# A decoder layer on eight cores: sums of squares taken during the projections, and attention on separate PSUM banks

### What is the reference?

```python
h = rms_norm(x, norm_mix_pre[i])
z = h @ w_in[i]
q, k, v, u, g_attn, g_pool = jnp.split(z, split_points, axis=-1)
y_attn = sliding_window_attention(q, k, v, attn_sinks[i]) @ w_branch_attn[i]
y_pool = multiscale_pool(u, w_pool[i], pool_scale[i]) @ w_branch_pool[i]
merged = jax.nn.sigmoid(g_attn) * y_attn + jax.nn.sigmoid(g_pool) * y_pool
x = x + rms_norm(merged @ w_out[i], norm_mix_post[i])
h = rms_norm(x, norm_ffn_pre[i])
up = causal_depthwise_conv(h @ w_up[i], conv_w[i], conv_b[i])
gate, val = jnp.split(up, 2, axis=-1)
x = x + rms_norm((jax.nn.gelu(gate, approximate=True) * val) @ w_down[i], norm_ffn_post[i])
ple_gate = jax.nn.sigmoid(rms_norm(x, norm_ple_gate[i]) @ w_ple_gate[i])
x = x + rms_norm(ple_gate * (p[i] @ w_ple[i]), norm_ple_post[i])
```

### Which lines change?

The norm's sum of squares no longer goes through 64 matmuls. ScalarE writes each chunk's square in float32 to a single buffer, VectorE adds it to an accumulator that shares its memory with `rstd_b`, and two float32 matmuls with ones sum over the partitions at the end. Behind three projections of each pass (`w_out`, `w_down`, `w_ple`) squares and adds are issued at the end of each group of four tiles; the two norms that stand before a projection loop over all 32 chunks in the new form. In attention the scores get the banks 0 to 3, values 4, sums 5, and the small halo products 6 and 7, with a dependency record for each bank. The input stage gets a third buffer, and the staging tile of `p` shares the square buffer.

```diff
-        sqt = [sb(f"sqt{i}", [128, NE], BF16) for i in range(2)]
+        sqf = [sb("sqf0", [128, NE], F32)]
+        ssq_acc = rstd_b
+        ones32 = sb("ones32", [128, 128], F32)
+        pstage = sqf[0][:, 0:256]
+        bankB = [Buf(f"bank{i}") for i in range(8)]
...
         def fm_rstd(Rt, RB):
-            ai = next_acc()
+            ssq_begin()
             for c in range(NCH):
-                q = c % 2
-                O("act", "activation", [RB[c]], [sqtB[q]], out=sqt[q][:], in_=Rt[:, c, :], func=AF.Square)
-                for h in range(2):
-                    O("pe", "matmul", [sqtB[q], constB], [accB[ai]], partial=True,
-                      out=acc[ai][:, h, 0:HN], lhsT=ones_f[:], rhs=sqt[q][:, h * HN:(h + 1) * HN],
-                      start=(c == 0), stop=(c == NCH - 1))
...
+                ssq_add(Rt, RB, c)
+            rstd_from_ssq()
...
+        def ssq_begin():
+            O("dve", "memset", [], [ssqB], ap=ssq_acc[:], constant=0.0)
+
+        def ssq_add(Rt, RB, f):
+            q = 0
+            O("act", "activation", [RB[f]], [sqfB[q]], out=sqf[q][:], in_=Rt[:, f, :], func=AF.Square)
+            O("dve", "tensor_tensor", [sqfB[q], ssqB], [ssqB], out=ssq_acc[:], in0=ssq_acc[:], in1=sqf[q][:],
+              op=ALU.add)
+
+        def rstd_from_ssq():
+            ai = next_acc()
+            for h in range(2):
+                O("pe", "matmul", [ssqB, constB], [accB[ai]], partial=True, out=acc[ai][:, h, 0:HN],
+                  lhsT=ones32[:], rhs=ssq_acc[:, h * HN:(h + 1) * HN], start=True, stop=True)
+            O("dve", "tensor_scalar", [accB[ai]], [rstdB], out=split2(rstd_b[:]), in0=acc[ai][:, 0:2, 0:HN],
+              scalar1=1.0 / D, scalar2=EPS, op0=ALU.mult, op1=ALU.add)
+            O("act", "activation", [rstdB], [rstdB], out=rstd_b[:], in_=rstd_b[:], func=AF.Sqrt)
+            O("dve", "reciprocal", [rstdB], [rstdB], out=rstd_b[:], in_=rstd_b[:])
...
         def evac_copy(Rt, RB, full):
             def f_(f, fi, ai):
...
+                return lambda: ssq_add(Rt, RB, f)
...
-            xsl = [xs_m, xs_m2]
+            xsl = [xs_m, xs_m2, xs_m3]
...
                 def att_S(fi, j=j):
-                    aS = [next_acc(), next_acc()]
-                    aO = next_acc()
-                    aD = next_acc()
...
-                                O("pe", "matmul", [kpB[j * 2 + s_], qB[fi]], [accB[aS[s_]]], partial=True,
-                                  out=acc[aS[s_]][:, reg // 512, reg % 512:reg % 512 + 128],
+                                O("pe", "matmul", [kpB[j * 2 + s_], qB[fi]], [bankB[bk]], partial=True,
+                                  out=acc[s_][:, reg // 512, reg % 512:reg % 512 + 128],
...
-                            O("pe", "matmul", [kpB[j * 2 + s_], qB[fi]], [accB[aO]], partial=True,
-                              out=acc[aO][:, 1, o0:o0 + 2], lhsT=kp[:, w * 128:(w + 1) * 128],
+                            O("pe", "matmul", [kpB[j * 2 + s_], qB[fi]], [bankB[6]], partial=True,
+                              out=acc[3][:, 0, o0:o0 + 2], lhsT=kp[:, w * 128:(w + 1) * 128],
...
-                    for (ao, kind) in ((aO, "v"), (aD, "d")):
+                    for (hb, e0, kind) in ((0, 0, "v"), (1, 8, "d")):
...
-                                    O("pe", "matmul", rb + [EB[par * 2 + s_]], [accB[ao]], partial=True,
-                                      out=acc[ao][:, 0, b * 128:(b + 1) * 128], lhsT=lt,
+                                    O("pe", "matmul", rb + [EB[par * 2 + s_]], [bankB[4 + hb]], partial=True,
+                                      out=acc[2][:, hb, b * 128:(b + 1) * 128], lhsT=lt,
...
                 def att_all(att_S=att_S, att_PV=att_PV):
+                    inherit(bankB, accB)
                     att_S(0)
                     for fi in range(4):
                         if fi + 1 < 4:
                             att_S(fi + 1)
                         att_PV(fi)
+                    inherit(accB, bankB)
...
+            ssq_begin()
             proj_fm(w_out, NCH, 0, NCH, lambda k, h: merged[:, k, h * HN:(h + 1) * HN], lambda k: [mgB[k]],
                     [HN, HN], evac_copy(R1, R1B, True))
-            post_scale(R1, R1B, 1)
+            post_scale_fused(R1, R1B, 1)
...
                 def evac_ple(f, fi, ai, fg=fg):
...
+                    return lambda: ssq_add(R3, R3B, cm)
```

More of the change, by code:

```diff
@@ L208, in build_nc @@
         ones_s = sb("ones_s", [128, 2, 128], BF16)
-        ones_f = sb("ones_f", [128, 128], BF16)
         rstd_b = sb("rstd_b", [128, NE], F32)
-        sqt = [sb(f"sqt{i}", [128, NE], BF16) for i in range(2)]
+        sqf = [sb("sqf0", [128, NE], F32)]
+        sqfB = [Buf("sqf0")]
+        ssq_acc = rstd_b
+        ones32 = sb("ones32", [128, 128], F32)
+        sq_i = [0]
         stat = sb("stat", [128, 16], F32)
-        pstage = sb("pstage", [128, 256], F32)
         pT = sb("pT", [128, 2, TP], BF16)
@@ L217, in build_nc @@
         rstdB = Buf("rstd_b")
-        sqtB = [Buf("sqt0"), Buf("sqt1")]
+        ssqB = rstdB
+        pstage = sqf[0][:, 0:256]
         statB = Buf("stat")
-        pstageB = Buf("pstage")
+        pstageB = sqfB[0]
         pTB = Buf("pT")
@@ L276, in build_nc @@
         xs_m2 = abytes(O_MG, 16384, F32)
+        xs_m3 = abytes(O_KP, 16384, F32)
+        kvtmpB = Buf("kvtmp")
         g0b = abytes(O_AT + 8192, 16384, F32)
@@ L336, in build_nc @@
         ALLB = (h0B + kpB + vpB + atB + poB + mgB + R1B + R2B + R3B + aB + h1B + h2B +
-                [spB, mgtmpB, ffB, xrB, ostB] + TMPB + xsrB + ostB2 + upcB)
+                [spB, mgtmpB, ffB, xrB, ostB, kvtmpB] + TMPB + xsrB + ostB2 + upcB)
         def dbg(name, ap, shape, dt, bufs):
@@ L360, in build_nc @@
         O("act", "activation", [constB], [constB], out=esink[:], in_=esink[:], func=AF.Exp)
-        O("dve", "memset", [], [constB], partial=True, ap=ones_f[:], constant=1.0)
+        O("dve", "memset", [], [constB], partial=True, ap=ones32[:], constant=1.0)
         O("dve", "memset", [], [constB], partial=True, ap=ones_s[:].rearrange("p a b -> p (a b)"), constant=0.0)
@@ L505, in rhs_h0e, with post_scale_fused @@
             return h0[:, k, 254 + h * HN:254 + (h + 1) * HN]
+        def ssq_begin():
[14 more added lines that the diff above has]
+            O("dve", "reciprocal", [rstdB], [rstdB], out=rstd_b[:], in_=rstd_b[:])
+        def post_scale_fused(Rt, RB, gidx):
+            rstd_from_ssq()
+            for c in range(NCH):
+                O("dve", "scalar_tensor_tensor", [rstdB, constB], [RB[c]], out=Rt[:, c, :], in0=Rt[:, c, :],
+                  scalar=gains[:, gidx, c:c + 1], in1=rstd_b[:], op0=ALU.mult, op1=ALU.mult)
         def evac_copy(Rt, RB, full):
@@ L527, in run_pass @@
             chk("const")
-            xsl = [xs_m, xs_m2]
-            xsB = [spB, mgtmpB]
+            xsl = [xs_m, xs_m2, xs_m3]
+            xsB = [spB, mgtmpB, kvtmpB]
+            inherit([kvtmpB], kpB + vpB)
             O("sp", "dma_start", [], [atB[1]], dma="cst4", out=g0b, in_=g0b_d)
             for t in range(6):
-                xq = xsl[t % 2]
-                xb = xsB[t % 2]
-                O("sp", "dma_start", [], [xb], dma=f"xs{t % 2}", out=xq, in_=x_rows(ps, t))
+                xq = xsl[t % 3]
+                xb = xsB[t % 3]
+                O("sp", "dma_start", [], [xb], dma=f"xs{t % 3}", out=xq, in_=x_rows(ps, t))
                 O("act", "activation", [xb], [statB, atB[0]], partial=True, out=sqjunk, in_=xq, func=AF.Square,
@@ L560, in run_pass @@
             dbg("h0", h0[:].rearrange("p c n -> p (c n)"), [128, NCH * NH], BF16, h0B)
+            inherit(kpB + vpB, [kvtmpB])
             O("pool", "memset", [], [mgtmpB], ap=wk_flat, constant=0.0)
@@ L624, in run_pass @@
                 proj_fm(w_in, NCH, g * 512, 4, rhs_h0e, lambda k: [h0B[k]], [HN, HN], evac_q)
-                st_ = {}
                 def att_S(fi, j=j):
                     par = fi % 2
-                    aS = [next_acc(), next_acc()]
-                    aO = next_acc()
-                    aD = next_acc()
-                    st_[fi] = (aO, aD)
                     for s_ in range(2):
@@ L638, in att_S @@
                                 reg = (b * 2 + w) * 128
-                                O("pe", "matmul", [kpB[j * 2 + s_], qB[fi]], [accB[aS[s_]]], partial=True,
-                                  out=acc[aS[s_]][:, reg // 512, reg % 512:reg % 512 + 128],
+                                bk = 2 * s_ + reg // 512
+                                O("pe", "matmul", [kpB[j * 2 + s_], qB[fi]], [bankB[bk]], partial=True,
+                                  out=acc[s_][:, reg // 512, reg % 512:reg % 512 + 128],
                                   lhsT=kp[:, kt * 128:(kt + 1) * 128],
@@ L643, in att_S @@
                         for w in range(2):
-                            o0 = 256 + s_ * 8 + w * 2
-                            O("pe", "matmul", [kpB[j * 2 + s_], qB[fi]], [accB[aO]], partial=True,
```

(32 more changed lines are left out.)

### What did one profiled run look like?

The page is one execution under the profiler, slowest core; times in us unless marked ns, Lnnn a source line. Parts: engine busy times, 40 slices in busy tenths (PEclk is TensorE's granted clock), DMA queues, the critical chain, the costliest instruction groups (busy, mean ns, idle before and its releaser), DMA issues.

```text
span 8473.4 us, 165746 instructions; the slowest of 8 cores (8450.2 to 8473.4 us)
## 1 busy us (share of the span) xinstructions
PE 7391.2 (87%) x63056; PEld 6155.3 (73%) x63056; DVE 2570.3 (30%) x3576; ACT 3521.8 (42%) x4095; POOL 26.2 (0%) x136
## 2 busy tenths in 40 slices
PE   4667999979999999987756679999799999999777
PEld 3555888858888888865535558888588888888655
DVE  2233222243333331223323332222333333311233
ACT  2222333336666653333322223333466666533333
POOL 0000000000000000000000000000000000000000
PEclk8778999979999999988877789999899999999888
DMA  3335888879999989967533358888688888899675
GB/s 103 112 113 179 283 281 281 284 222 290 292 291 289 290 273 302 301 210 227 180 109 107 120 185 284 277 283 281 225 286 289 292 289 290 276 300 301 209 229 177
DMA packets 1049167, 2036.84 MB, mean 240 GB/s; under 512 B 93632, under 2 KB 119488, under 8 KB 1041472
## 3 DMA queue, kind: packets, MB, share of 16 engines
q1 hardware_dynamic: 1048384, 2026.24, 74.2%
HBM read 1992.38 MB, written 33.62 MB: 239 GB/s over the span
## 4 chain that ended last, share of the span: by engine, by line
PE 82%; DVE 8%; ACT 4%; DMA 3%; issue 3%; DVEq 0%; POOL 0%; ACTq 0%; SPq 0%; POOLq 0%
PE acc L126 82%; DVE sb_arena L126 7%; ACT sb_arena L126 2%; DMA sb_stg<-w_up 1%; ACT sb_sqt L126 1%; DMA sb_arena<-scr 1%; DMA sb_arena<-xh 1%; DMA out<-sb_arena 0%; DVE sb_rstd_b L126 0%; ACT sb_wbf L126 0%; DMA sb_arena<-invc 0%; DVEq L125 0%; ACT L126 0%; DMA sb_stg<-w_in 0%; ACT sb_sgple L126 0%
## 5 line engine op out<-in xcount | busy, mean ns | idle before, releaser
L126 PE MATMUL acc<-sb_arena,sb_wbf 128*128 128x258 bf16 (+3 forms) x57856 | 6624.1, 276 | 266.9 <-ACT sb_arena L126 115.2
L126 PEld LDWEIGHTS acc<-sb_arena,sb_wbf 128*128 128x128 bf16 x57856 | 5634.2, 98 | 1255.0 <-issue 358.4
L126 ACT ACTIVATE sb_wbf<-sb_stg 128x1024 bf16<-128x1024 f32 (+1 forms) x2536 | 2640.8, 1046 | 3755.6 <-PE acc L126 3071.9
L126 DVE CAST sb_wbf<-sb_stg 128x1024 bf16<-128x1024 f32 x1128 | 781.4, 694 | 3033.9 <-PE acc L126 2571.3
L126 ACT ACTIVATE sb_arena<-acc 128x516 f32<-128x516 f32 (+9 forms) x884 | 480.3, 610 | 766.8 <-PE acc L126 617.0
L126 DVE TENSOR_SCALAR sb_arena<-sb_arena,sb_convp 128x512 f32<-128x512 f32 x344 | 186.7, 543 | 1610.0 <-ACT sb_arena L126 1610.0
L126 PE MATMUL acc<-sb_arena 128*128 128x384 bf16 (+3 forms) x2688 | 341.0, 295 | 267.3 <-DVE sb_arena L126 136.5
L126 DVE SCALAR_TENSOR_TENSOR sb_arena<-sb_arena,sb_convp 128x512 f32<-128x512 f32 x688 | 517.1, 752 | 71.9 <-DVE sb_arena L126 0.5
L126 PEld LDWEIGHTS acc<-sb_arena 128*128 128x128 bf16 x2688 | 249.0, 114 | 358.6 <-issue 290.0
L126 PE MATMUL acc<-sb_ident,sb_arena 128*128 128x128 f32 x960 | 160.2, 343 | 327.0 <-DVE sb_arena L126 309.4
L126 PEld LDWEIGHTS acc<-sb_ident,sb_arena 128*128 128x128 f32 x960 | 150.0, 183 | 337.6 <-issue 337.4
(11 more groups left out here) (32 smaller groups left out, 570.5 us busy)
## 6 DMA issues: line engine op xcount, KB each, us to landing
sb_stg<-w_up SPq DMA_DIRECT2D x1344, 512.0 KB, 5.2
sb_stg<-w_in SPq DMA_DIRECT2D x784, 512.0 KB, 5.1
sb_stg<-w_down SPq DMA_DIRECT2D x688, 512.0 KB, 5.2
sb_stg<-w_out SPq DMA_DIRECT2D x256, 512.0 KB, 5.3
sb_stg<-w_pg SPq DMA_DIRECT2D x256, 512.0 KB, 5.2
sb_stg<-w_ba SPq DMA_DIRECT2D x128, 512.0 KB, 5.3
sb_stg<-w_bp SPq DMA_DIRECT2D x128, 512.0 KB, 5.2
sb_arena<-xh SPq DMA_DIRECT2D x22, 2048.0 KB, 10.0
```

What stands on the lines that cost most here:

```text
L126: inst = getattr(engine, fn[0])(**fn[1])
```

### How long did it take before?

| what | value |
|---|---|
| timed, median of 2 runs | 9202.75 us (9074.61 and 9330.9) |
| the profiled execution's own time | 8474.97 us |
| its span on the slowest core | 8473.4 us (all cores 8450.2 to 8473.4) |
| mean granted TensorE clock, of full speed | 0.924 to 0.927 |
| TensorE matmuls busy | 7391.2 us, 87% |
| ScalarE busy | 3521.8 us, 42% |
| VectorE busy | 2570.3 us, 30% |
| weight and activation DMA, share of 16 engines | 74.2% |
| chain that ended last | PE 82%, DVE 8%, ACT 4%, DMA 3%, issue 3% |

### What happened to the run time?

The edit cost 1.7% of the run time.

The kernel became slower: the ratio to the kernel before is 1.0171, with a 95% interval of 1.0138 to 1.0204. It takes 8621 to 8682 us, the kernel before 8485 to 8568. The profiled execution has a span of 8632.2 us, 158.8 us more than before, so the two traces can be compared directly.

A forecast was written before the change was run, and what follows sets the result against it. TensorE was taken to bound the kernel, busy for 87% of the span. The terms, -96 + 90 - 80 + 105 = +19 us, were read as no change: 9215 us, range 9030 to 9380.

The forecast's parts named there:

- ends of projection groups: Four squares and adds ahead of the next slab casts: about 2.5 us of stall in each of 42 inner groups, 105 us.
- four unfused norms: The four norms before a projection keep the full loop in the new form: 45 us for 22.5, 90 us lost.
- six fused norms: Only the last four squares and adds stay behind the projection; each keeps about 6 us, saves about 16: 96 us saved.
- attention banks: Separate banks end the score matmuls' wait for the division: a head pair from 12.4 to about 9.2 us, about 80 us saved.
- step of one chunk: New norm loop with one square buffer: square 0.64, add 0.58 and two handovers about 0.2 us in turn, 1.42 us.
- the way to a slower kernel: Late casts also delay the next weight loads: each inner group loses 8 us, then 9450 us; over 2% slower given 0.09.
- third input buffer: Input stage: claimed to give nothing, as no later load is on the start's chain.

### Why was the prediction wrong?

The prediction was no change, with a sum of +19 us. The kernel is 1.7% slower, and the profiled span grew by 158.8 us. The main cause is the new form of the sum of squares in the four norms that are not fused and stand before a projection. With the old loop put back in these four alone, and all else of the change kept, the kernel took 0.9994 of the time of the kernel before (0.9976 to 1.0012), against 1.0171 with the whole change. Its term is the largest and the one missed by most, 75 of the 141 us between the sum predicted and the sum measured below. The second cause is about as large: the squares and adds at the ends of projection groups hold up the weight casts. With the same instructions spread over the next group the one timing was 8487.53 us, 1.7% below the changed kernel. The fused norms and the attention save as much as one of the two costs, so undoing either brings the kernel back to where it was. Taken from the first pass and doubled, the terms are:

| term | predicted | measured |
|---|---|---|
| four unfused norms | +90 us | +165 us (2 x (32.1 + 50.6), against the run with the old loop) |
| ends of projection groups | +105 us | +155 us (2 x 77.3), 116 of it TensorE standing still, 39 its lower clock |
| six fused norms | -96 us | about -88 us (what is left of the stretches behind the three projections) |
| attention banks | -80 us | -72 us (run alone) |
| sum | +19 us | +160 us |

- **The unfused norms were mis-sized, in two steps.** The prediction took each old loop as 22.5 us of bare time in all four. That was read at a fused norm and holds before the up-projection. Before the gate the old sums ran beside the loads of the residual, and only 3.7 us of them stayed bare, in the kernel before and in the run with the old loop. In the new form the adds stand on VectorE behind the last residual add, so the whole new loop of 52 us is bare. This is a matter of where the adds stand among VectorE's in-order instructions and not of the single buffer: with two square buffers the stretch before the gate was still 22.9 us longer than with the old loop. No run put the adds between the residual adds, so that this would hide them is not shown. Counting the bare time right adds 2 x (22.5 - 3.7) = 38 us to the term.
- **The step of one chunk was 1.65 us and not 1.42,** which adds 0.23 x 128 = 29 us more; with the 38 us these are 67 of the 75 us by which the term was too small. The prediction took a quarter of an add over four chunks (2.31 us, so 0.58) for the add over one; it takes 0.69 us. It allowed 0.2 us for two handovers; VectorE was idle 0.95 us between adds, 0.64 of them the square, so the handovers take 0.31. A second buffer brought the pace to 0.82 us a chunk and shortened each of these norms by 28 us. The Trainium skill, "VectorE: DVE Perf Modes", section "The TRN2 errata — SBUF-src ops pay a fixed extra latency per instruction", gives a float32 add as (N + 151) cycles at 0.96 GHz; an estimate by it for 514 and 2056 columns is 693 and 2299 ns. This trace agrees, with 694 ns and 2.30 us.
- **At the group ends the stop was right and the clock was left out.** Squares and adds at the end of a group hold VectorE's and ScalarE's next slab casts, and TensorE stops after the three slabs cast ahead. The prediction had 2.5 us in each of 42 inner groups. The stop was that size: 2.50 us at most group ends in `w_out`, and 116 us more of TensorE standing still in the two passes, 2.75 us a group. Missing in the sum is what follows the stop. TensorE's busy time for the same matmuls grew by 10.7, 5.3 and 3.5 us in `w_out`, `w_down` and the gate, 39 us in two passes of the 50 by which the term was too small; eight us behind one stop had 57 matmuls at a granted clock of 0.79, eight us in the middle of a group 73 at 1.00. The rest is a second stop, mostly in `w_out`: where weight loads behind the late casts came late too, TensorE stopped again at the next group end (2.39 and 3.02 us at two of them). The prediction had named this as the way to a slower kernel. That second stop is read from the trace. The hold-up itself is shown by a run: with the same squares and adds spread between the casts of the next group the span fell by 146 us, to 8485.9 us, and 72 of the 77 us of a pass were gone, the longer busy time among them.
- **The fused norms save what was predicted.** In the first pass they are about 17, 14 and 13 us shorter (111.27 us less 94.05, 136.04 less 122.32, and 22.6 less 9.8 from the end of the gate's projection to its statistics). But a fused projection lost more at its group ends than its norm gained: 77 us against 44 in a pass. By these rows the fusing alone, as the change issues it, is a loss; no run had it alone.
- **Attention was right.** A head pair went from 12.4 to 8.8 us, where 9.2 were predicted, and with the banks alone the kernel took 0.9915 of the time (0.9892 to 0.9937). The first pass gained 41 us between the first query projection and the projection behind the last head group. Of these 6.5 us came back before `w_out` with the banks alone, and 10 us in the whole change; why, stays open.
- **The third input buffer was put at nothing, and may have saved a little.** It was not tried alone. In the first pass the input stage ends at 273.2 us after and 273.9 before, and at 276.3 in the run that has the new banks and two buffers. In the second pass TensorE's wait between the input stage and the first key projection is 12.3 us in both kernels with two buffers and 7.4 us in all four with three.
- **The level of the forecast,** 9215 us, stood on the two first timings, 9330.9 and 9074.61 us, though the profiled execution beside them took 8475. It also lies 7 us below what the sum gives (9202.75 + 19). The change in per cent is what can be judged: about +0.1% was forecast, +1.7% measured.

### What carries over to other kernels?

Ask of every loop that is rewritten what it ran beside. A sum that leaves TensorE for VectorE joins VectorE's queue, and is bare if an instruction ahead of it in that queue waits for a DMA (52 us here, where 3.7 were bare). Work moved to the end of a projection group stands ahead of the weight casts of the next slabs: spread it between them, and count how many slabs are cast ahead (three here, 5.4 us). When you price a stop of TensorE, price the slower matmuls behind it too: here they were a quarter of the loss at the group ends. Two engines that passed one buffer back and forth took the sum of their times and both handovers, 1.65 us a chunk; a second buffer brought 0.82, near the slower engine's 0.69.

### What did the runs show of the hardware?

- A float32 reciprocal of 514 columns took 3.37 us on VectorE and an add 0.69 us. In the new attention loop the reciprocal is 3.35 of 8.8 us, and TensorE waits behind it.
- The two handovers between ScalarE and VectorE took 0.31 us together in the unfused norms (VectorE idle 0.95 us around a square of 0.64).
- In the stretch between `w_down` and the gate TensorE was busy 42 us before and 10 us after, and the granted clock was 0.52 in both, so nearly all of it was at the lower level, 1.2 of 2.4 GHz. The old matmuls with ones did not keep the clock up, and the change lost nothing by taking them away there. In `w_out`, where stops of 2.5 us came in between groups in which TensorE had been busy throughout, the granted clock fell from 1.00 to 0.96, and TensorE's busy time for the same 2032 matmuls rose by 10.7 us, a part of that stretch's 34.6 us.
